# Sliding-block buffers laid over dead rows, earlier weight requests, and store waits moved to the split parts

**Profile.** The page is one execution under the profiler, slowest core; times in us unless marked ns, Lnnn a source line. Parts: engine busy times, 40 slices in busy tenths (PEclk is TensorE's granted clock), DMA queues, the critical chain, the costliest instruction groups (busy, mean ns, idle before and its releaser), DMA issues.

```text
span 1433.5 us, 23616 instructions
## 1 busy us (share of the span) xinstructions
PE 1362.3 (95%) x7794; PEld 1157.9 (81%) x7794; DVE 1033.9 (72%) x1468; ACT 895.5 (62%) x1975; POOL 595.5 (42%) x540
## 2 busy tenths in 40 slices
PE   6999888999999999998999999999999999999988
PEld 5787777888888878888878998778888877788767
DVE  3766665677677676554788778988888998888931
ACT  6743333545555455444777777877777888878831
POOL 4120000201201102234577665776665776665842
PEclk9999998999999999999999999999999999999999
DMA  7135557554645556488699866665755654445634
GB/s 282 39 104 222 215 203 215 155 144 141 177 131 161 158 142 171 154 246 248 199 262 265 232 177 177 197 188 159 229 176 160 206 170 151 137 125 151 189 118 120
DMA packets 267536, 254.39 MB, mean 177 GB/s; under 512 B 22448, under 2 KB 198184, under 8 KB 266648
## 3 DMA queue, kind: packets, MB, share of 16 engines
q1 hardware_dynamic: 267416, 252.88, 59.3%
HBM read 165.84 MB, written 87.16 MB: 176 GB/s over the span
## 4 chain that ended last, share of the span: by engine, by line
PE 48%; issue 2%; DVE 2%; DMA 2%; SPq 1%; ACT 1%; POOL 1%; DVEq 0%; ACTq 0%; POOLq 0%
PE c_turn L2195 8%; PE bank L2228 7%; PE bank L2229 7%; PE bank L2230 7%; PE c_score L2183 4%; PE c_o L2208 4%; PE c_score L2184 4%; PE c_o L2209 4%; PE bank L2243 1%; DMA gateT<-c_part 1%; PE c_score L2186 1%; DVE f_kept L2112 1%; POOL c_weight L2002 1%; ACT cache_k_rows L2032 0%; SPq L1459 0%
## 5 line engine op out<-in xcount | busy, mean ns | idle before, releaser
L2002 POOL TENSOR_TENSOR c_weight<-cache_k_rows,f_kept 128x512 f32<-128x512 f32 (+2 forms) x320 | 307.4, 978 | 144.9 <-PE c_turn L2195 126.9
L104 PE MATMUL bank<-XH,w_w_hi 128*128 128x512 f32 (+1 forms) x736 | 278.1, 378 | 1.7 <-POOL w_w_lo L76 1.5
L2112 DVE TENSOR_TENSOR_SCAN f_kept<-f_keep,f_kept,c_score 128x513 f32<-128x513 f32 x192 | 245.3, 1278 | 27.0 <-ACT cache_k_rows L2032 14.8
L106 PE MATMUL bank<-XH,w_w_lo 128*128 128x512 f32 (+1 forms) x736 | 259.2, 352 | 0.0
L105 PE MATMUL bank<-XL,w_w_hi 128*128 128x512 f32 (+1 forms) x736 | 258.6, 351 | 0.0
L2040 ACT ACTIVATE c_w_hi<-c_turn 128x512 fp32r<-128x512 f32 (+1 forms) x320 | 171.6, 537 | 126.5 <-PE c_turn L2195 124.4
L2120 DVE TENSOR_TENSOR c_w_lo<-c_turn,c_w_hi 128x512 fp32r<-128x512 f32 (+1 forms) x320 | 191.6, 599 | 59.4 <-ACT c_w_hi L2040 57.2
L2029 ACT ACTIVATE f_keep<-c_score 128x512 f32<-128x512 f32 (+2 forms) x320 | 170.6, 533 | 10.6 <-PE c_score L2184 5.0
L2032 ACT ACTIVATE cache_k_rows<-c_score 128x512 f32<-128x512 f32 (+2 forms) x320 | 173.5, 542 | 0.9 <-POOL c_weight L2002 0.9
L2195 PE MATMUL c_turn<-ident,c_weight 128*128 128x128 f32 x1088 | 171.6, 273 | 0.1
L2195 PEld LDWEIGHTS c_turn<-ident,c_weight 128*128 128x128 f32 x1088 | 134.1, 140 | 29.9 <-DVE c_w_lo L2120 1.3
(11 more groups left out here) (263 smaller groups left out, 2971.1 us busy)
## 6 DMA issues: line engine op xcount, KB each, us to landing
f_k<-k_parts SPq DMA_DIRECT2D x80, 256.0 KB, 3.8
f_v<-v_parts SPq DMA_DIRECT2D x80, 256.0 KB, 2.7
w_w_raw<-in_w_in SPq DMA_DIRECT2D x34, 512.0 KB, 4.7
f_q<-q_parts SPq DMA_DIRECT2D x64, 256.0 KB, 4.8
v_parts<-b_vpart SPq DMA_DIRECT2D x16, 512.0 KB, 3.5
c_gate_in<-gateT SPq DMA_DIRECT2D x32, 256.0 KB, 3.7
c_o_in<-oT SPq DMA_DIRECT2D x32, 256.0 KB, 4.3
f_w_raw<-in_w_out SPq DMA_DIRECT2D x16, 512.0 KB, 4.7
```

What stands on the lines that cost most here:

```text
L104: pe.matmul(out, w.hi[n][:, dt, :], xh, start=(dt == 0), stop=False)
L106: last = pe.matmul(out, w.lo[n][:, dt, :], xh, start=False, stop=(dt == DT - 1))
L2002: pool.tensor_tensor(weight[:, u.number % 2, j, 0:n], take[:, j, 0:n], kept[:, j, 1:n + 1], ALU.mult).then_inc(weighted, 1)
L2112: dve.tensor_tensor_scan(kept[:, j, down], keep[:, c % 2, down], score[c % 2][:, 0:1].to_broadcast([P, n]), above, ALU.mult, ALU.bypass).t ...
```

**Timings so far.**

| what | value |
|---|---|
| time, median of 3 runs | 1437.52 us (1437.35 to 1440.55) |
| the profiled execution: its own time, its span | 1435.5 us, 1433.5 us |
| TensorE matmuls busy | 1362.3 us (95%) |
| VectorE busy | 1033.9 us (72%) |
| ScalarE busy | 895.5 us (62%) |
| GpSimd busy | 595.5 us (42%) |
| granted TensorE clock, mean | 0.993 |
| 16 DMA engines, hardware queue | 59.3% of the span, mean 177 GB/s |

**Reference program.**

```python
def project(x, norm_g, w_in, q_norm_g, k_norm_g):
    z = rms_norm(x, norm_g) @ w_in
...
    win_q = rms_norm(p[4].reshape(B, T, WIN_HEADS, HEAD_DIM), q_norm_g)
    win_k = rms_norm(p[5].reshape(B, T, WIN_KV_HEADS, HEAD_DIM), k_norm_g)
    win_v = p[6].reshape(B, T, WIN_KV_HEADS, HEAD_DIM)
    return sb_q, sb_k, sb_v, p[3], win_q, win_k, win_v, p[7]

def reference(...):
    sq, sk, sv, sg, wq, wk, wv, wg = project(xp, norm_g[l], w_in[l], q_norm_g[l], k_norm_g[l])
    sb_o = sb_prompt(sq, sk, sv)                                # stick-breaking attention, 8 heads x 64
    win_o = window_prompt(wq, wk, wv, slopes, attn_sink[l])     # sliding window of 128 frames, 8 query heads, 2 K/V heads
    xp = combine(xp, sb_o, sg, win_o, wg, w_out[l])             # x + concat(o * silu(gate)) @ w_out
```

**Change tried.** Four things are changed. `a_vraw` and `a_vrow` are allocated right behind `x_rows`, and `b_vpart` behind `b_vwin`, so that the sliding blocks' buffers (`qpart`, `khi`, `klo`, `vwin`) lie over X and V rows. The first block's loads go from tick 18, behind all stores of the window part, to tick 8, behind the stores up to piece `NORMED - 3` (22 of 0 to 24) and the clearing of the blocks, which itself goes from tick 20 to tick 0. The weights for the next but one chunk are requested after the store of piece 1 of a chunk in place of piece 3. The wait for the stores of piece m - 2 goes from `norm` to `high` and `low`, and stays in `norm` only where `nst` itself was stored.

```diff
--- before.py
+++ after.py
@@ -147,13 +147,13 @@
     sem = lambda name: ctx.enter_context(nc.semaphore(name))
     w, block, seam = s.weights, s.block, s.seam
     x_last = sb("x_rows", [P, QB, D])
+    vraw = sb("a_vraw", [P, 2, SB + NS])
+    vrow = sb("a_vrow", [P, QB, P])
     sq = sb("a_sq", [P, SB])
     raw = sb("a_raw", [P, 2, SB])
     root = sb("a_root", [P, SB])
     nst = sb("a_nst", [P, 2, SB])
     nh, nl = sb("a_nh", [P, 2, SB], F32R), sb("a_nl", [P, 2, SB], F32R)
-    vraw = sb("a_vraw", [P, 2, SB + NS])
-    vrow = sb("a_vrow", [P, QB, P])
     gcol = sb("gcol", [P, DT])
     ssq, rstd = sb("ssq", [P, NSB, QB]), sb("rstd", [P, NSB, QB])
     ssq_s, rstd_s = sb("ssq_s", [NS, 1]), sb("rstd_s", [NS, 1])
@@ -205,6 +205,11 @@
             eng.wait_ge(stored[g], stored_before(NORMED + (NORMED + g) % 2))
         eng.wait_ge(v_stored, v_stores(NG))
 
+    def stored_through(eng, last):
+
+        for g in range(2):
+            eng.wait_ge(stored[g], 16 * sum(stores(e) for e in range(g, last + 1, 2)))
+
     def v_all_stored(eng):
 
         eng.wait_ge(v_stored, v_stores(NG))
@@ -214,6 +219,7 @@
         eng.wait_ge(x_stored, 2 * (NSB - 1) * 16)
 
     seam.all_stored, seam.v_all_stored, seam.x_stores = all_stored, v_all_stored, x_stores
+    seam.stored_through = stored_through
     x_sb = s.x_prompt.rearrange("(s j p) d -> s p j d", p=P, j=QB)
 
     @block.sync
@@ -269,7 +275,7 @@
             if m == NG + 1:
                 v_store(4)
             n_store(m)
-            if t == 3 and c < QC:
+            if t == 1 and c < QC:
                 load_weights(sp, s, w, c + 3, COL_WQ + P * (c + 2) if c < QC - 1 else COL_K)
             if c <= NSB - 1 and t in (1, 3):
                 parts, xx = ((s.xh_parts, s.XH) if t == 1 else (s.xl_parts, s.XL))
@@ -363,6 +369,7 @@
         def high(m):
             n = PIECES[m % NG][1]
             act.wait_ge(normed, m + 1)
+            after(act, stored[m % 2], stored_before(m))
             act.activation(nh[:, m % 2, 0:n], nst[:, m % 2, 0:n], ACT.Copy).then_inc(n_hi, 1)
 
         def empty_v(k):
@@ -506,7 +513,8 @@
             dve.wait_ge(rooted, m + 1)
             dve.reciprocal(root[:, 0:n], root[:, 0:n]).then_inc(inverted, 1)
             dve.wait_ge(inverted, m + 1)
-            after(dve, stored[m % 2], stored_before(m))
+            if m >= 2 and stores(m - 2) == 3:
+                dve.wait_ge(stored[m % 2], stored_before(m))
             dve.wait_ge(group_free, normed_take(m) + 1)
             dve.scalar_tensor_tensor(out=nst[:, m % 2, 0:n], in0=raw[:, m % 2, 0:n], scalar=gain,
                                      in1=root[:, 0:n], op0=ALU.mult, op1=ALU.mult).then_inc(normed, 1)
@@ -514,6 +522,7 @@
         def low(m):
             n = PIECES[m % NG][1]
             dve.wait_ge(n_hi, m + 1)
+            after(dve, stored[m % 2], stored_before(m))
             dve.tensor_tensor(nl[:, m % 2, 0:n], nst[:, m % 2, 0:n], f32(nh[:, m % 2, 0:n]),
                               ALU.subtract).then_inc(n_lo, 1)
 
@@ -751,7 +760,7 @@
     GROUPS_ALL = CHUNKS * NG
     STEPS = T // P * KV
     BEGIN = [24 + 11 * st for st in range(STEPS)]
-    LAST_SUM, ARRIVE, CLEAR = 2, 18, 20
+    LAST_SUM, FIRST_BLOCK, ARRIVE, CLEAR = 2, 8, 18, 20
     CACHE = CHUNKS * TICKS - 4
     END = CHUNKS * TICKS + 12
     GATE_LOADS = [(CHUNKS - 1) * TICKS, (CHUNKS - 1) * TICKS + 14]
@@ -761,11 +770,11 @@
     raw_s = sb("b_raw_s", [P, NS])
     rows = [sb("b_rows", [P, QB, P])[:], s.cache_k_rows[:, 2, :].rearrange("p (j c) -> p j c", j=QB)]
     parts = [sb("b_part", [P, 2, SB + NS], F32R)[:], s.cache_k_rows[:, 0:2, :].bitcast(F32R)]
-    vpart = sb("b_vpart", [P, 2, QB, P], F32R)
     qpart = sb("b_qpart", [P, HEADS, P], F32R)
     khi = sb("b_khi", [P, KV, 2, P], F32R)
     klo = sb("b_klo", [P, KV, 2, P], F32R)
     vwin = sb("b_vwin", [P, 2, KV, P], F32R)
+    vpart = sb("b_vpart", [P, 2, QB, P], F32R)
     prob = sb("b_prob", [P, 2, GROUP, 2 * P])
     pt_hi = [sb(f"b_pt_hi{n}", [P, GROUP * P], F32R) for n in range(2)]
     pt_lo = [sb(f"b_pt_lo{n}", [P, GROUP * P], F32R) for n in range(2)]
@@ -910,14 +919,17 @@
                 sp.wait_ge(w.lo_ready, CHUNKS + w.before)
             if x in GATE_LOADS:
                 s.ring.load_raw(sp, s, GATE_LOADS.index(x))
+            if x == FIRST_BLOCK:
+                seam.stored_through(sp, NORMED - 3)
+                sp.wait_ge(start_done, 1)
+                load_block(0)
+                load_v_block(0)
             if x == 9:
                 seam.n_store(NORMED - 2)
             if x == 14:
                 seam.n_store(NORMED - 1)
             if x == ARRIVE:
                 seam.all_stored(sp)
-                load_block(0)
-                load_v_block(0)
                 sp.dma_start(sink[:], s.attn_sink.to_broadcast([P, HEADS])).then_inc(sinks_in, 16)
             if x == CACHE:
                 sp.wait_ge(part_stored[1], 16 * (4 * PAIRS - 1))
@@ -1136,11 +1148,13 @@
                 seam.low(NORMED - 2)
             if x == 13:
                 seam.low(NORMED - 1)
-            if x == CLEAR:
-                seam.all_stored(dve)
+            if x == 0:
+                seam.v_all_stored(dve)
                 dve.memset(f32(khi[:, :, 1, :]), 0.0)
                 dve.memset(f32(klo[:, :, 1, :]), 0.0)
                 dve.memset(f32(vwin[:, 1]), 0.0).then_inc(start_done, 1)
+            if x == CLEAR:
+                seam.all_stored(dve)
             if x == BEGIN[0]:
                 dve.wait_ge(sinks_in, 16)
                 dve.wait_ge(s.dist_ready, 9)
```

**Effect.** The edit saved 1.1% of the run time.

The kernel takes 1422.45 us (median of 4 runs, 1420.8 to 1426.15) against 1437.43 us for the kernel before beside it (1435.14 to 1440.55). The ratio is 0.9885, 95% interval 0.9865 to 0.9906, so 1.15% faster. The span of the profiled execution is 1420.4 us against 1433.5, and the mean granted clock 0.996 against 0.993.

A forecast was written before the change was run, and what follows sets the result against it. TensorE was taken to set the pace, losing time in three kinds of stops and the slower clock behind them: 6.3 + 2.5 + 5.3 + 1.4 + half of (2.6 + 1.7) = 17.6 us, less 1.6, giving 1421.5 us, range 1415 to 1431.

The forecast's parts named there:

- 6.7 for the scores: Before the first sliding block's scores: the 5.3 us wait for a late-issued load goes, with 1.4 us of clock behind it.
- half of 4.3 for the first turn: At the seam's first turn: a shorter ScalarE and VectorE chain saves half of a 2.6 us stop and 1.7 us clock loss.
- less 1.6: Deduction of 1.6 us: seven block loads go ahead of the last norm and first K stores, moving waits to the parts.
- The failed step: Last projection chunks: TensorE's 6.3 us waiting for squares behind ScalarE's late weight split go with loads requested two pieces sooner.
- 2.5 us of clock: Behind the long stop before a sum: granted clock of 0.50 loses about 2.5 us, regained when the stop goes.
- Off TensorE's path: VectorE's norm: its store waits do not hold TensorE; leaving them there keeps the whole change's time within 2 us, 1421 to 1425.

**Why the total was right and its shares were not.**

**The main cause.** The gain of 1.15% (0.9885, 0.9865 to 0.9906) has three parts, and the largest is the one that the prediction gave no direct share: taking the store waits out of VectorE's norm. With that alone the kernel took 1428.9 us, 0.9924 of the time before (0.9898 to 0.995); with everything but that, 1430.04 us, 0.9934 (0.9914 to 0.9954), 7.6 us more than the whole change. The earlier weight loads alone gave 0.9973 (0.9954 to 0.9993), the earlier sliding blocks alone 0.9965 (0.9949 to 0.9981).

**The total.** I forecast 1421.5 us, and 1422.45 us was measured. From the first split of weights to the last sum of squares the whole change saved 9.8 us (120.2 to 110.4), from there to the first scores 6.5 us (27.7 to 21.2). I had set 8.8 us for the first and 7.3 us for the second (6.7 for the scores, half of 4.3 for the first turn, less 1.6). Of the 7.3 us, 1.4 are the clock behind the first scores, which lies outside of the second stretch. Of the 16.3 us saved, 15.0 show in the medians and 13.1 in the spans of these two executions: from the first scores to the end the kernel after took 1203.9 us, the kernel before 1201.3. That the first stretch came out near its 8.8 us was luck: the earlier loads, to which I gave all of it, saved 4.7 alone, and the store waits, which I had counted for the second stretch, brought the rest.

**The failed step: "the 6.3 us are sums that wait for the square, and the square stands behind a weight split that waits for its load; with the load sooner the 6.3 us go", with 2.5 us of clock.** I followed the chain of waits one link back, to a load that ended last, and took its stop for its price. Two kernels contradict that. With the weights requested sooner and nothing else changed, no wait for weights was left, yet TensorE still lost 4.2 us before its sums and the stretch to the last sum shrank by 4.7 us in place of 8.8. With only the store waits moved, ScalarE waited for the weights exactly as long as before, 14.5 us, but TensorE lost 0.8 us at each load in place of up to 4.0, and the stretch shrank by 6.7 us.

What the runs showed in its place is a ring. The norm of piece m waited for the stores of piece m - 2, since they share a buffer. ScalarE's copy of piece m + 2 into `raw` waited for that norm, and its square roots, its parts and the next split came behind the copy. VectorE makes the low part of piece 3 right behind the norm of piece 4; the store of piece 3 follows, the weight request stood in the queue behind that store, and the next chunk's split waited for the load. These lines of VectorE are from the kernel before, in one turn of that ring, with the idle time before each in brackets:

```profile
156.44 0.75 DVE L511 SCALAR_TENSOR_TENSOR a_nst<-a_raw,qk_gain,a_root 128x512 f32<-128x512 f32 x1 [1.25 <-DMA norm_lo<-a_nl]
157.11 0.69 DVE L517 TENSOR_TENSOR a_nl<-a_nst,a_nh 128x512 fp32r<-128x512 f32 x1
...
160.97 0.50 DVE L511 SCALAR_TENSOR_TENSOR a_nst<-a_raw,qk_gain,a_root 128x272 f32<-128x272 f32 x1 [1.08 <-DMA norm_lo<-a_nl]
...
169.74 0.50 DVE L511 SCALAR_TENSOR_TENSOR a_nst<-a_raw,qk_gain,a_root 128x272 f32<-128x272 f32 x1 [1.97 <-DMA norm_lo<-a_nl]
```

The three waits add 4.3 us in a turn. Two of the three were released by stores that landed late, behind much larger ones in the queue. These are requests of SyncE at that time: the stores of X parts, 2048 KB each, and the norm stores that released the first and the third wait.

```profile
147.12 0.46 SPq L276 DMA_DIRECT2D xh_parts<-XH  x1
...
151.79 0.93 SPq L227 DMA_DIRECT2D norm_lo<-a_nl  x1
...
159.17 0.70 SPq L276 DMA_DIRECT2D xl_parts<-XL  x1
...
162.46 1.11 SPq L227 DMA_DIRECT2D norm_lo<-a_nl  x1
```

The stores of X parts took 7.9 and 9.2 us to land, the two norm stores behind them 4.6 and 7.2 us; the norm store that released the second wait, with no such store just ahead of it, took 2.7 us.

With the store waits alone moved a chunk took 27.0 us in place of about 30.4, 3.4 us less, and the weights were requested sooner though that line was not touched. These are one load's request and the split that it ended, first in the kernel before, then with the store waits moved:

```profile
158.67 0.46 SPq L64 DMA_DIRECT2D w_w_raw<-in_w_in  x1
...
163.48 1.06 ACT L71 ACTIVATE w_w_hi<-w_w_raw 128x1024 fp32r<-128x1024 f32 x1 [4.96 <-DMA w_w_raw<-in_w_in]
```

```profile
156.84 0.46 SPq L64 DMA_DIRECT2D w_w_raw<-in_w_in  x1
...
161.59 1.06 ACT L71 ACTIVATE w_w_hi<-w_w_raw 128x1024 fp32r<-128x1024 f32 x1 [4.68 <-DMA w_w_raw<-in_w_in]
```

The split before these stood at 133.24 us in the first and 134.59 us in the second, so the request came 25.4 us behind it in the first and 22.2 in the second: the load was late in part because the chain was late. With the load requested sooner as well, a chunk takes 25.5 to 26.1 us with no stop of TensorE in it; that is TensorE's own work. So the late load is worth 1 us a chunk when the store waits are gone (27.0 to about 25.9), and 1.7 when they are not (30.4 to 28.7).

**"Off TensorE's path."** The store waits on VectorE, 12.7 us in nine, I credited only with shortening the lag where the window part ends and the pair part begins. No wait of TensorE names them. But ScalarE's largest wait in the stretch, 29.3 us in ten for VectorE's norm, was in the trace and I did not ask what held the norm. After the change it is 16.2 us, and ScalarE's wait for TensorE went from 21.5 to 40.2 us.

**The first scores: 5.3 us and 1.4 of clock.** I had forecast that with the earlier block loads the stop of 5.3 us before the sliding window's first scores goes, and the half clock behind it. The stop did go, and behind the first scores the clock stayed at 1.00. With only the blocks changed the stretch from the last sum to the first scores shrank by 6.2 us, on top of the other two parts by 3.7 (24.9 to 21.2). The 5.3 us are in both; the rest is the first turn and the clock. With the blocks alone the clock showed 1.00 in that stretch, where the kernel before had lost 1.7 us. In the whole change it fell to 0.70 behind a stop of 1.9 us at the turn of the sample rows, about 1.5 us of work. That stop is no price of the earlier loads: with the weights and the store waits changed, and the blocks not, it was 1.8 us.

The price shows behind the first scores. The first store of rows was requested behind the first block's seven loads and the last stores of window K, and VectorE waited for it before it could fill the row buffer again. These lines are from the kernel after:

```profile
207.95 0.69 DVE L1104 COPY b_rows<-b_turned 128x512 f32<-128x512 f32 x1
...
214.56 0.64 SPq L902 DMA_DIRECT2D out_sb_k_prompt<-b_rows  x1
...
217.88 0.69 DVE L1104 COPY b_rows<-b_turned 128x512 f32<-128x512 f32 x1 [6.91 <-DMA out_sb_k_prompt<-b_rows]
```

TensorE's stops of 0.8, 0.3 and 0.8 us stand behind that, from 227 to 236 us. A wait of 6.7 to 6.9 us for a row buffer is in all four kernels with the blocks changed and in none of the four without; that TensorE's stops come from it is read from their order and was not tested. From the first scores to the end, by one execution each, the four with the blocks changed took 1203.9 to 1209.5 us and the four without 1201.3 to 1203.8. The 1.6 us that I took off for these loads were too few by these figures: in the whole change this rest grew by about 2.5 us, though the 1.4 us of clock came back in it.

**The first turn: half of 2.6 and 1.7 us.** I had counted half of the stop before the first turn of a projected piece, and half of the clock lost behind it. The stop of 2.6 us went in the whole change, but the clock loss did not: it stands a little later, behind the stop of 1.9 us just named. With the weights alone the first turn's stop grew to 3.8 us, with the store waits alone it shrank to 0.4. In the four kernels with the store waits moved it was 0.4 us or nothing, in the four others 1.7 to 3.8: it too came from the chain of ScalarE and VectorE, and the store waits decide it.

**The clock.** After the stop of 4.05 us before a sum the granted clock was 0.50 for the next five microseconds, its lower level of 1.2 GHz; with the weights alone or the store waits alone that stop was 0.8 us or less and the clock there stayed at 1.00. So the 2.5 us of this term were there, and either part alone won them back.

The store that released the norm at 160.97 us had its last request issued at 158.19 us, 2.8 us before. The Trainium skill, "DMA: Bandwidth & Descriptors", in the two cost components of its section on the anatomy of one DMA (issued there by GpSimd, here by SyncE), gives a fixed cost of about 2.0 us for a transfer, most of it the confirmation that the last byte has landed; 2.8 us, transfer included, agrees. The 4.6 and 7.2 us of the two stores behind X parts go well beyond it. The Trainium skill, "Perfetto Trace Analysis", Optimization Strategy, says that the same gap repeating on the engine that should be saturated can mean too few buffers. It fits here: TensorE's gap stood once in each of three chunks, and the wait for the release of a two-deep buffer was its largest cause (6.3 us of gaps fell to 2.4 with that wait moved, to 4.2 with the loads earlier). A third buffer was not tried.

What stays open: the times of the single parts overlap in their intervals, so that the shares at the end are known to some 3 us only; the two stretches, up to the last sum and from there to the first scores, are from one execution each. Whether the layout alone, without earlier loads, does anything was not tried, nor whether the norm's waits go if the stores of X parts are requested elsewhere.

**What to carry to other kernels.**

Where a stop repeats once per chunk, look for a ring: ask of each wait what made its releaser late, until the path comes back to where it started; the price of a wait is what the next-slowest limit leaves of it, not its length. A wait for a buffer belongs at the instruction that writes that buffer, not earlier in a chain that others wait for: here moving it gave the largest part of 15 us. And when several waits lie in one ring, change each alone and all but each, since neither view alone gives the shares: here the earlier loads saved 4.7 us up to the last sum and the store waits 6.7 by themselves, 9.8 us together.

**What was not expected of the hardware.**

A stop of the same length did not always move the clock. TensorE stopped 1.94 us at the turn of the sample rows in the kernel after, and 1.95 us with the weight request left late. The stop ended at 208.8 us in the first and at 211.6 in the second. These are the windows around it, first of the kernel after, then of that other kernel (columns: stretch, busy PE, PEld, DVE, ACT, POOL, PEclk, DMA share, GB/s):

```profile
205.00:210.00 5.00, 3.06 (x14) 2.21 (x13) 4.80 (x10) 3.25 (x5) 0.40 (x1) 0.95 0.94 202
210.00:215.00 5.00, 5.00 (x19) 3.96 (x19) 0.94 (x2) 0.00 (x0) 1.97 (x1) 0.70 1.01 363
```

```profile
205.00:210.00 5.00, 4.21 (x20) 2.94 (x18) 4.86 (x6) 2.03 (x6) 0.00 (x0) 1.00 0.89 254
210.00:215.00 5.00, 3.41 (x18) 2.83 (x18) 3.66 (x7) 2.29 (x4) 2.40 (x1) 1.00 1.01 264
215.00:220.00 5.00, 5.00 (x28) 4.26 (x27) 0.00 (x0) 1.98 (x4) 0.00 (x0) 1.00 0.97 342
```

The clock fell to 0.70 behind the first and stayed at 1.00 behind the second. At 0.70 over 5 us that is about 1.5 us of work. A longer pair shows the same. Before the first turn TensorE stopped 3.81 us with the weights requested earlier alone, and 3.78 us with the blocks changed as well; the five microseconds behind were

```profile
213.00:218.00 5.00, 3.30 (x16) 2.44 (x16) 4.51 (x9) 2.27 (x5) 0.00 (x0) 1.00 0.58 180
```

```profile
212.00:217.00 5.00, 4.68 (x16) 3.65 (x16) 4.81 (x8) 0.78 (x2) 0.00 (x0) 0.71 0.94 229
```

What decided between the two levels is not shown. So a sum that charges each stop with a fixed loss of clock is uncertain by as much.
